# Mamba-2 mixer entry: splitting the scaled input ahead of the dt copy, and four decay broadcasts without staggering waits

### Which function is being tuned?

```python
def ssd_mixer(x, w_in, conv_w, conv_b, dt_bias, a_log, d_skip, norm_g, w_out):
    z, xbc, dt = jnp.split(x @ w_in, [SSD_D_INNER, SSD_D_INNER + SSD_CONV_DIM], axis=-1)
    xbc = jax.nn.silu(causal_depthwise_conv(xbc, conv_w) + conv_b)
    ...
    dt = jax.nn.softplus(dt.astype(jnp.float32) + dt_bias.astype(jnp.float32))
    a = -jnp.exp(a_log.astype(jnp.float32)).reshape(SSD_GROUPS, SSD_HPG)
    y = ssd_chunked(xs, dt, a, bm, cm)
    ...

def ssd_chunked(xs, dt, a, bm, cm):
    a_cum = jnp.cumsum(dt_c * a, axis=2)
    seg = a_cum[:, :, :, None] - a_cum[:, :, None, :]
    decay = jnp.exp(jnp.where(causal, seg, -jnp.inf))
    ...
```

### What does the change do?

On GpSimd, the wait ahead of the second, third and fourth broadcast is left out. On ScalarE, the four roundings into `xt_hi` come before the split of block 3 and the table load. On VectorE, the four subtractions into `xt_lo` and the split of block 3 come before the copy of the dt product.

```diff
                     for q in range(4):
-                        if q >= 1:
-                            pool.wait_ge(block_used, base[p] + 4 + q)
                         rows_ = seg_rows[16 * q:16 * (q + 1), :].rearrange("(a h) l -> a (h l)", a=1)
@@ ScalarE
                 rstd_row_copy(p)
-                split(b0 + 3)
-                act.add_instruction(mybir.InstLoadActFuncSet(
-                    act_func_set_id=LOG_EXP_SET, name=nc.get_next_instruction_name(),
-                    engine=mybir.EngineType.Activation))
                 for i in range(QUARTERS):
                     h, n = i % 2, i // 2
                     act.wait_ge(xs_scaled, i + 1)
                     act.activation(xt_hi[:, 4 * n:4 * (n + 1), h * P:(h + 1) * P],
                                    xg[:, i, :].rearrange("p (k t) -> p k t", k=4), ACT.Copy).then_inc(xs2_hi_done, 1)
+                split(b0 + 3)
+                act.add_instruction(mybir.InstLoadActFuncSet(
+                    act_func_set_id=LOG_EXP_SET, name=nc.get_next_instruction_name(),
+                    engine=mybir.EngineType.Activation))
@@ VectorE
                     dve.tensor_tensor(x4, x4, rstd_row[:, h * P:(h + 1) * P].unsqueeze(1).to_broadcast([P, 4, P]),
                                       ALU.mult).then_inc(xs_scaled, 1)
+                for i in range(QUARTERS):
+                    h, n = i % 2, i // 2
+                    t = (slice(None), slice(4 * n, 4 * (n + 1)), slice(h * P, (h + 1) * P))
+                    dve.wait_ge(xs2_hi_done, i + 1)
+                    dve.tensor_tensor(xt_lo[t], xg[:, i, :].rearrange("p (k t) -> p k t", k=4),
+                                      xt_hi[t].bitcast(F32), ALU.subtract).then_inc(xs2_lo_done, 1)
+                split(b0 + 3)
                 dve.wait_ge(block_used, b0 + 2)
                 dve.tensor_copy(dt_chan, bank[0][0:SSD_HEADS, 0:SEQ]).then_inc(dt_copied, 1)
-                split(b0 + 3)
                 dve.wait_ge(rstd_done, p + 1)
...
                                   acum[:, 0:SSD_HEADS], ALU.subtract).then_inc(dt_dve, 1)
-                for i in range(QUARTERS):
-                    h, n = i % 2, i // 2
-                    t = (slice(None), slice(4 * n, 4 * (n + 1)), slice(h * P, (h + 1) * P))
-                    dve.wait_ge(xs2_hi_done, i + 1)
-                    dve.tensor_tensor(xt_lo[t], xg[:, i, :].rearrange("p (k t) -> p k t", k=4),
-                                      xt_hi[t].bitcast(F32), ALU.subtract).then_inc(xs2_lo_done, 1)
                 split(b0 + 5)
```

### What did one profiled run look like?

One profiled execution on the slowest core, in us unless ns is written; L12 is line 12 of the kernel. 1 busy time (PEld: TensorE's weight loads), 2 busy tenths in 40 slices (PEclk: granted clock), 3 DMA queues, 4 the chain that ended last, 5 costly groups with the idle time before them and its releaser, 6 DMA issues.

```text
span 2051.1 us, 25359 instructions
## 1 busy us (share of the span) xinstructions
PE 2022.4 (99%) x10363; PEld 1710.9 (83%) x10363; DVE 1555.9 (76%) x1489; ACT 1177.0 (57%) x1231; POOL 158.9 (8%) x160
## 2 busy tenths in 40 slices
PE   7999999999999999999999999999999999999998
PEld 6888987888888889988888888988888888988886
DVE  7778556868887879968778778778788777457776
ACT  6546555555665666656656556455555555555554
POOL 1000000000100014320001000000001000001000
PEclk9999999999999999999999999999999999999999
DMA  9877533887687485368876867658877776425863
GB/s 280 262 216 230 169 99 105 245 262 230 195 251 230 127 267 145 124 224 240 240 221 192 255 219 194 206 189 241 246 230 215 232 219 232 144 83 137 255 227 109
DMA packets 242183, 419.87 MB, mean 205 GB/s; under 512 B 10668, under 2 KB 92932, under 8 KB 241556
## 3 DMA queue, kind: packets, MB, share of 16 engines
q1 hardware_dynamic: 216020, 363.65, 52.4%
q0 software_dynamic: 26048, 54.61, 14.8%
HBM read 417.14 MB, written 1.08 MB: 204 GB/s over the span
## 4 chain that ended last, share of the span: by engine, by line
PE 87%; DVE 7%; ACT 3%; issue 1%; DMA 1%; POOL 0%; SPq 0%; DVEq 0%; POOLq 0%; ACTq 0%
PE bank L1500 51%; PE bank L1613 22%; PE bank L1506 8%; DVE w_lo L1056 3%; PE bank L1647 2%; DVE arena L1371 2%; ACT w_hi L707 1%; PE bank L1786 1%; PE bank L1778 1%; PE bank L1533 1%; ACT arena L954 0%; PE bank L1779 0%; DMA arena<-seg_rows 0%; PE bank L1787 0%; DMA stage<-in_ffn_w_gu 0%
## 5 line engine op out<-in xcount | busy, mean ns | idle before, releaser
L1056 DVE TENSOR_TENSOR w_lo<-stage,w_hi 128x2048 fp32r<-128x2048 f32 (+1 forms) x225 | 517.1, 2300 | 162.8 <-ACT w_hi L707 161.6
L1056 DVE TENSOR_TENSOR w_lo<-arena,w_hi 128x2048 fp32r<-128x2048 f32 (+1 forms) x196 | 444.4, 2268 | 171.5 <-ACT w_hi L707 170.8
L707 ACT ACTIVATE w_hi<-stage 128x2048 fp32r<-128x2048 f32 (+1 forms) x225 | 425.4, 1892 | 216.7 <-PE bank L1500 142.4
L707 ACT ACTIVATE w_hi<-arena 128x2048 fp32r<-128x2048 f32 (+1 forms) x196 | 371.9, 1898 | 241.3 <-PE bank L1500 158.8
L1500 PE MATMUL bank<-w_hi,mt_hi 128*128 128x512 f32 x928 | 367.4, 396 | 2.7 <-ACT arena L909 1.4
L1500 PE MATMUL bank<-w_lo,mt_hi 128*128 128x512 f32 x928 | 361.6, 390 | 0.0
L1500 PE MATMUL bank<-w_hi,mt_lo 128*128 128x512 f32 x928 | 361.0, 390 | 0.0
L1500 PE MATMUL bank<-w_hi,xt_hi 128*128 128x512 f32 x704 | 279.6, 397 | 1.6 <-DVE w_lo L1056 1.1
L1500 PE MATMUL bank<-w_lo,xt_hi 128*128 128x512 f32 x704 | 275.6, 391 | 0.0
L1500 PE MATMUL bank<-w_hi,xt_lo 128*128 128x512 f32 x704 | 251.6, 390 | 0.0
L1500 PEld LDWEIGHTS bank<-w_hi,mt_hi 128*128 128x128 f32 x928 | 174.4, 188 | 38.5 <-issue 4.3
(11 more groups left out here) (207 smaller groups left out, 2778.4 us busy)
## 6 DMA issues: line engine op xcount, KB each, us to landing
arena<-in_ffn_w_gu SPq DMA_DIRECT2D x81, 1024.0 KB, 5.3
stage<-in_ffn_w_gu SPq DMA_DIRECT2D x79, 1024.0 KB, 5.2
stage<-in_ffn_w_down SPq DMA_DIRECT2D x96, 512.0 KB, 4.6
arena<-in_ffn_w_down SPq DMA_DIRECT2D x80, 512.0 KB, 4.7
arena<-in_ffn_w_gu POOLq DMA_DIRECT2D x29, 1024.0 KB, 9.7
stage<-in_ffn_w_gu POOLq DMA_DIRECT2D x19, 1024.0 KB, 8.8
stage<-in_ffn_w_gu SPq DMA_DIRECT2D x18, 512.0 KB, 8.7
stage<-in_sb_w_qkv SPq DMA_DIRECT2D x16, 512.0 KB, 4.3
```

Source lines behind the costliest of these rows:

```text
L707: act.activation(w_hi[q][:, 0:c], stage[s][:, 0:c], ACT.Copy).then_inc(hi_done, 1)
L1056: dve.tensor_tensor(w_lo[q][:, 0:c], stage[s][:, 0:c], w_hi[q][:, 0:c].bitcast(F32), ALU.subtract).then_inc(lo_done, 1)
```

### How long did it take before?

| | |
|---|---|
| time, median of 3 runs | 2052.9 us (2052.83 to 2053.53) |
| profiled execution, its own time | 2052.83 us |
| span of its trace | 2051.1 us |
| TensorE (PE) busy | 2022.4 us, 99% |
| VectorE (DVE) busy | 1555.9 us, 76% |
| ScalarE (ACT) busy | 1177.0 us, 57% |
| GpSimd (POOL) busy | 158.9 us, 8% |
| granted TensorE clock, mean | 0.998 of full speed |
| chain that ended last, by engine | PE 87%, DVE 7%, ACT 3%, issue 1%, DMA 1% |

### What did the forecast say?

TensorE, busy 99% of the span, was taken as the bound. A 3.6 us standstill less 1.4 given back left 2.2 us, perhaps a few tenths more; predicted 2054.9 us, range 2053.2 to 2058.2.

### Did it help?

Slower: a run takes 0.53% more time than it did.

The changed kernel took 2064.45 us (median of 5 runs, 2063.74 to 2064.89) beside 2053.53 us for the kernel before (5 runs, 2052.83 to 2054.66): ratio 1.0053, 95% interval 1.0042 to 1.0065. It is slower by 10.9 us, where 2 us had been forecast.

The account below looks back on a forecast made before the run.

Parts of the forecast that it names:

- The dt copy, forecast at 3.6 us of standstill: At the dt transposes: VectorE's copy, behind block 3's whole split, ends at 708.2, so TensorE stands still about 3.6 us.
- The 1.4 us given back: At 732.10 TensorE's 1.44 us wait for ScalarE's z copy, tied to little-moving decay data, was to offset part of the standstill.
- TensorE does not wait for the broadcasts, so I count nothing: Four 1 MB broadcasts starting together instead of 5.4 us apart: VectorE needs them in order, TensorE does not wait; counted nothing.
- The forecast's slower case: Broadcasts crowd out the weight loads; a block's split comes about 4 us late on top of 2.2 us, giving 2059 us.
- some 0.5 us later: First broadcast on GpSimd: issued some 0.5 us later, not earlier, since the cumulated vector comes behind TensorE's late transposes.

### Why was the prediction wrong: one cost was right, one was left at zero?

The forecast was 2 us slower (its sum came to 2.2); the kernel became 10.9 us slower (ratio 1.0053, 1.0042 to 1.0065). The main cause has two parts: (a) the copy of the dt product stood behind a whole block's split, which stopped TensorE for 3.5 us and then left it at half clock; (b) the four 1 MB broadcasts went out together, the first 0.5 us ahead of the load of weight block 8, which then took 15.8 us instead of 4.9 and held up ScalarE and with it TensorE. With the three waits put back and the new order kept the kernel took 2058.7 us (ratio 1.0021), so (b) is the larger part, about 6 us of the 11. With the waits taken away and the old order kept it took 2054.0 us (ratio 0.9999), so (b) needs the new order.

**The dt copy, forecast at 3.6 us of standstill: right, with a term missing.** The sum of roundings, ScalarE's split, VectorE's split and the copy led to an end at 708.2; it ended at 708.85 in a trace that was already 0.66 us later ahead of the change, and TensorE waited 3.50 us. What was missing is the clock. Behind the idle time the matmuls took 0.63 us instead of 0.39 for about 3 us (granted clock 0.50, which is 1.2 GHz), and from the dt transposes to the cumulated vector's copy it took 8.17 us instead of 6.73, 1.44 us more. With the dt copy put first, that wait was gone and the clock stayed at 1.00 in that stretch. So this part cost 5.0 us, not 3.6.

**The 1.4 us given back: wrong in sign.** TensorE's wait for the z copy was to be swallowed by the delay. It grew to 5.79 us, since the copy is queued on ScalarE behind the split of block 8, and ScalarE stood still 8.91 us for that block's data. I took the copy to hang on the decay data, as it does in the kernel before, and did not follow what else stands ahead of it in ScalarE's order. In two runs the new order was kept and that load spared, once by putting the three waits back and once by holding the last three broadcasts until block 8 had landed; there the wait was 1.1 and 1.3 us, so nearly nothing was given back. In both the copy did hang on the decay data: VectorE waited 3.3 and 3.5 us for the second broadcast, which these runs issue late (726.53 and 731.13 us), and ScalarE 2.1 and 2.3 us for VectorE. Whether the 1.4 us would have come back with early broadcasts and an uncrowded load is not shown.

**"TensorE does not wait for the broadcasts, so I count nothing": the step that failed.** In the changed kernel TensorE indeed never waited for a broadcast's data; but their bytes share the DMA engines with weights that somebody does need. From 726 to 732 us in the changed kernel the two queues got 259 and 278 packets, nearly one for one, of 7.6 and 2.1 KB: the weights got 0.57 of 2.55 MB. The Trainium skill, page "DMA: Bandwidth & Descriptors", section "Queues, rings and completion order", says that each engine goes round between the queue rows it has work for, a packet at a time; this trace agrees, by those two counts, though it is not shown that the page's packet and the profile's are the same unit. A share by packets is a share by bytes only where the packets are alike.

The price of (b) is the z wait's growth, 4.35 us, and the low clock behind that wait, 1.93 us (from the start of block 7 to the table load 22.31 us instead of 20.38): 6.3 us. The forecast's slower case had named this mechanism (broadcasts that crowd out the weight loads), and given it about 4 us without the clock.

**Why the removed waits alone would have been free.** In the old order they cost nothing: ratio 0.9999 (0.9989 to 1.0008). There `xt_lo`, the low half of the scaled input, was late and held the store of the cumulated vector that precedes the first broadcast, so that block 8's load, released by VectorE's split of block 5, went out 0.9 us ahead of the broadcasts and took 5.0 us. The change made `xt_lo` early. The first broadcast then hung on the cumulated vector alone: it was issued 4.4 us behind the copy of that vector (717.08 to 721.51) instead of 6.2 (711.41 to 717.62), while the load of block 8 stayed at 5.0 us behind it (722.04) instead of 5.2 (716.6). The order of the two swapped: the load was 1.0 us ahead and came to be 0.5 us behind. The run with the dt copy first shows that this does not need TensorE's delay: with TensorE held only 1.2 us, the broadcast was still 1 us ahead of the load, which took 15.5 us. And the changed kernel with only the last three broadcasts held until block 8 had landed took 2059.5 us, with that load at 7.0 us and the z wait at 1.3 us.

I had looked at when the first broadcast is issued against before ("some 0.5 us later"), which was mis-sized (3.9 us later in the traces, of which 0.66 lay ahead of the change) and beside the point; the number to work out was when it is issued against the load of block 8.

### What carries over to other kernels?

Before a wait ahead of a bulk DMA is taken away, list the loads that are issued within a few us of it, and ask which engine stands still if each of them takes three times as long; in an in-order engine, what stands behind that load is delayed too, though it needs none of it. A wait that looks idle can be what spaces the traffic. And price a stop of a busy TensorE as the stop plus what the following matmuls lose at half clock, here 1.4 to 2.7 us behind stops of 3.5 to 6.1 us.

### What did the runs show of the hardware?

- Two queues on the same DMA engines got nearly equal packets, not equal bytes: 259 packets (1.98 MB) against 278 (0.57 MB) in 6 us of the changed kernel, and 395 (2.85 MB) against 395 (0.40 MB) in 8 us with only the waits taken away. It does not hold in every stretch: in the kernel before, from 728 to 730 us, the counts were 42 and 701, and whether both queues had work on every engine there is not shown. A 1 MB load took 4.9 to 5.0 us when it was issued 0.9 to 1.0 us ahead of the first broadcast, even with four of them behind it, 7.0 to 7.3 us behind one 1 MB broadcast, and 15.5 to 15.8 us when four went out together, the first 0.5 to 1.0 us ahead of it.
- The same idle time of TensorE had different prices: after 3.5 us the granted clock of 0.50 cost 1.4 us in one kernel and 2.7 us in two others (8.17 us against 9.41 and 9.41 for the stretch that takes 6.73 us at full clock). After 5.8 us it cost 1.9 us, after 6.1 us 2.6 us. What sets where in this range it falls stays open. The Trainium skill, page "TensorE: Matmul & The Clock Gate", Part 1, says that idleness brings the lower rate and that activity releases it; these traces agree, with 0.50 behind each of these waits. Behind the wait of 1.4 us in the kernel before, and behind that of 1.2 us at the running sums with the dt copy put first, the clock stayed at 1.00.
